# Decaying a delta rule's new values in ScalarE's eviction, in place of decaying its keys on GpSimd

**Profile.** How to read it: one execution, slowest core, us unless ns; L and a number is a source line. 1 busy time by engine, 2 the same in 40 slices (tenths; PEclk the granted TensorE clock), 3 DMA queues, 4 the chain that set the end, 5 groups by cost and what they waited for, 6 DMA issues and landing times. The chain is left out here.

```text
span 1477.5 us, 19136 instructions; the slowest of 8 cores (1464.6 to 1477.8 us)
## 1 busy us (share of the span) xinstructions
PE 1274.8 (86%) x7127; PEld 1091.0 (74%) x7127; DVE 854.2 (58%) x1716; ACT 593.5 (40%) x1397; POOL 270.9 (18%) x172
## 2 busy tenths in 40 slices
PE   2999999999999999994977869797988788886775
PEld 1788888888888888873846758677777777776655
DVE  5432255226522553245676887879787879797723
ACT  4344333443343334342234453636262534453322
POOL 1311112111211121103343321111111111111103
PEclk9999999999999999996979889999999989997778
DMA  7502211222113211214112221212121212121002
GB/s 205 87 29 60 58 43 38 42 58 54 41 29 72 59 31 42 45 44 136 57 58 52 56 74 32 69 33 68 33 59 42 54 33 68 33 69 26 11 29 86
DMA packets 75139, 81.77 MB, mean 55 GB/s; under 512 B 30848, under 2 KB 59656, under 8 KB 74792
## 3 DMA queue, kind: packets, MB, share of 16 engines
q1 hardware_dynamic: 75048, 80.55, 21.6%
HBM read 70.31 MB, written 10.22 MB: 55 GB/s over the span
## 5 line engine op out<-in xcount | busy, mean ns | idle before, releaser
L556 PE MATMUL bank<-h_hi,w_hi 128*128 128x512 f32 x672 | 275.7, 410 | 5.5 <-POOL w_lo L2087 5.5
L556 PE MATMUL bank<-h_hi,w_lo 128*128 128x512 f32 x672 | 265.5, 395 | 0.0
L556 PE MATMUL bank<-h_lo,w_hi 128*128 128x512 f32 x672 | 264.4, 393 | 0.0
L2087 POOL TENSOR_TENSOR w_lo<-w_raw,w_hi 128x1024 fp32r<-128x1024 f32 (+1 forms) x64 | 149.9, 2344 | 615.8 <-ACT w_hi L1728 615.8
L1168 DVE SCALAR_TENSOR_TENSOR arena<-bank,arena 128x384 f32<-128x384 f32 (+2 forms) x96 | 51.6, 538 | 250.7 <-PE bank L627 250.4
L556 PEld LDWEIGHTS bank<-h_hi,w_hi 128*128 128x128 f32 x672 | 128.0, 190 | 29.3 <-issue 6.2
L556 PEld LDWEIGHTS bank<-h_hi,w_lo 128*128 128x128 f32 x672 | 127.4, 190 | 28.1
L556 PEld LDWEIGHTS bank<-h_lo,w_hi 128*128 128x128 f32 x672 | 128.0, 190 | 22.8
L1728 ACT ACTIVATE w_hi<-w_raw 128x1024 fp32r<-128x1024 f32 (+1 forms) x88 | 89.9, 1025 | 73.0 <-PE bank L556 43.4
L1393 DVE SCALAR_TENSOR_TENSOR arena<-arena,conv_w 128x1024 f32<-128x1024 f32 (+1 forms) x96 | 108.0, 1125 | 2.9
L1765 ACT ACTIVATE arena<-bank 128x512 f32<-128x512 f32 (+1 forms) x96 | 50.3, 524 | 147.8 <-PE bank L639 147.4
(11 more groups left out here) (239 smaller groups left out, 2458.9 us busy)
## 6 DMA issues: line engine op xcount, KB each, us to landing
w_raw<-d_wA SPq DMA_DIRECT2D x40, 512.0 KB, 4.0
w_raw<-d_wB SPq DMA_DIRECT2D x40, 512.0 KB, 3.8
arena<-d_xT SPq DMA_DIRECT2D x16, 512.0 KB, 8.1
arena<-gate_rows SPq DMA_DIRECT2D x24, 256.0 KB, 6.5
arena<-xch SPq DMA_DIRECT2D x8, 528.0 KB, 4.6
xch<-arena SPq DMA_DIRECT2D x4, 528.0 KB, 7.0
xch<-arena SPq DMA_DIRECT2D x8, 264.0 KB, 5.6
arena<-bias_copies SPq DMA_DIRECT2D x16, 128.0 KB, 6.9
```

What stands on the lines that cost most here:

```text
L556: mm = pe.matmul(ps_proj[n][:, :], wt, ht, start=(r == 0), stop=(r == per - 1))
L2087: pool.tensor_tensor(w_lo[:, b, 0:n], w_raw[:, b, 0:n], w_hi[:, b, 0:n].bitcast(F32), ALU.subtract).then_inc(w_lo_done, 1)
```

**Starting point.**

- time, median of 3 runs: 1482.83 us (1479.93 to 1483.69)
- profiled execution, its own time: 1479.61 us
- span of its slowest core (core 5): 1477.8 us
- spans of all cores: 1464.6 to 1477.8 us
- TensorE matmul busy: 1274.8 us (86%)
- VectorE busy: 854.2 us (58%)
- ScalarE busy: 593.5 us (40%)
- GpSimd busy: 270.9 us (18%)
- mean granted TensorE clock, core 5: 0.934

**Task.**

```python
q = l2_normalize(q) * DK ** -0.5
k = l2_normalize(k)
g_last = gc[..., -1]
k_dec = kc * jnp.exp(g_last[..., None] - gc)[..., None]

def step(state, xs):
    qk_i, qd_i, w_i, u_i, kd_i, gl_i = xs
    v_new = u_i - jnp.einsum('bhcd,bhde->bhce', w_i, state)
    out = jnp.einsum('bhcd,bhde->bhce', qd_i, state) + jnp.einsum('bhcs,bhse->bhce', qk_i, v_new)
    state = state * jnp.exp(gl_i)[..., None, None] + jnp.einsum('bhcd,bhce->bhde', kd_i, v_new)
    return state, out
```

**Change tried.** The keys are no longer decayed. ScalarE evicts the new values a second time, scaled by the decay of each token (for the backward direction, by decay times beta over the squared norm, a new factor that VectorE makes per head), into `v_dec`; the state's increment is the product of the plain turned keys and `v_dec`. The turned keys are held twice, by the head's parity. The unscaled or beta-scaled `v_new` is now evicted after the `v_dec` of both directions, and for the backward direction only where an attention product reads it. A head has 18 such evictions where it had 12.

```diff
@@ -74,8 +74,8 @@
 
 GSGN, EG, KDX, EGL, NBETA, COEF, BETA = range(7)
 
-NORM, R2, RBETA, NB_FWD, NB_BWD, COEF_R2, BETA_R2 = range(7)
-TOKEN_STEPS = 7
+NORM, R2, RBETA, NB_FWD, NB_BWD, COEF_R2, BETA_R2, KDX_R2 = range(8)
+TOKEN_STEPS = 8
 O_STEPS = 6
 NK = 7
 CONV_OF = (1, 0, 2)
@@ -291,6 +291,7 @@
         state = take(DIRS, P)
         rhs = take(DIRS, P)
         v_new = take(DIRS, P)
+        v_dec = take(DIRS, P)
         orms = take(OWN_CH)
         q_eps = take(2, OWN_CH)
         raw_q = take(OWN_WIN)
@@ -299,11 +300,9 @@
         raw_end = used[0]
         z_silu = take(2, OWN)
         sq_q = raw_q[:, 0:OWN]
-        kdec_f = take(IN_CH - 1, P)
-        kdec_b = take(NC, P)
         vv_f = take(IN_CH, P)
         vv_b = take(NC, P)
-        nat_k = take(NC, P)
+        nat_k = take(2, NC, P)
         cv_q = take(OWN)
         kT2 = take(2, NC, P)
         qT = take(IN_CH, P)
@@ -461,7 +460,6 @@
         second_out = sem("second_out")
         fin_made = sem("fin_made")
         fin_out = sem("fin_out")
-        kdec_done = sem("kdec_done")
         osq_step = sem("osq_step")
         orms_done = sem("orms_done")
         oscaled = sem("oscaled")
@@ -473,9 +471,9 @@
         qkt_back = sem("qkt_back")
         orms_inv = sem("orms_inv")
         rows_copied_out = sem("rows_copied_out")
-        ks_made, qs_made, qs_out, r_out, vn_made, vn_out, ds_made, od_made, st_out = (
+        ks_made, qs_made, qs_out, r_out, vn_made, vn_out, vd_out, ds_made, od_made, st_out = (
             [sem(f"{n}{d}") for d in range(DIRS)]
-            for n in ("ks_made", "qs_made", "qs_out", "r_out", "vn_made", "vn_out", "ds_made", "od_made", "st_out"))
+            for n in ("ks_made", "qs_made", "qs_out", "r_out", "vn_made", "vn_out", "vd_out", "ds_made", "od_made", "st_out"))
 
 
         W_FREE = 2
@@ -960,7 +958,7 @@
                 pe.wait_ge(fin_out, G0 + UNIT_GROUPS)
                 pe.wait_ge(vv_out, h + 1)
                 pe.wait_ge(vb_out, h * 2 + 2)
-                pe.wait_ge(kdec_done, h * 2 + 2)
+                pe.wait_ge(nat_out, h * 2 + 2)
                 kT = kT2[:, h % 2, :, :]
 
 
@@ -996,13 +994,14 @@
                                   start=True, stop=True).then_inc(vn_made[d], 1)
                     fill(i, 1)
                     for d, c in ends(i):
-                        pe.wait_ge(vn_out[d], turns(h, d) + i + 1)
                         if i < LAST[d]:
-                            pe.matmul(psum[6 + d][:, P:2 * P], (kdec_f, kdec_b)[d][:, c, :], v_new[:, d, :],
+                            pe.wait_ge(vd_out[d], moves(h, d) + i + 1)
+                            pe.matmul(psum[6 + d][:, P:2 * P], nat_k[:, h % 2, c, :], v_dec[:, d, :],
                                       start=True, stop=True).then_inc(ds_made[d], 1)
                     for d, c in ends(i):
                         if c < IN_CH:
                             own = c % OWN_CH
+                            pe.wait_ge(vn_out[d], h * IN_CH + (i if d == FWD else i - OUT_CH) + 1)
                             pe.matmul(o_bank[:, own * P:(own + 1) * P], qkt[:, unit_of(c, d), :], v_new[:, d, :],
                                       start=(i == 0), stop=(d == BWD and c < OWN_CH),
                                       skip_group_check=True).then_inc(od_made[d], 1)
@@ -1421,6 +1420,9 @@
                                   ALU.mult).then_inc(token_step, 1)
                 dve.tensor_tensor(t[:, BETA_R2, :], gate_h[:, BETA, BWD, :], t[:, R2, :],
                                   ALU.mult).then_inc(token_step, 1)
+                dve.wait_ge(token_step, T + 5)
+                dve.tensor_tensor(t[:, KDX_R2, :], gate_h[:, KDX, BWD, :], t[:, BETA_R2, :],
+                                  ALU.mult).then_inc(token_step, 1)
 
 
             def token_norms(h):
@@ -1428,7 +1430,7 @@
                 T = h * TOKEN_STEPS
                 dve.wait_ge(rn_sqrt, h + 1)
                 dve.tensor_tensor(t[:, NORM, :], t[:, NORM, :], t[:, RBETA, :], ALU.mult).then_inc(token_step, 1)
-                dve.wait_ge(token_step, T + 6)
+                dve.wait_ge(token_step, T + 7)
                 dve.tensor_tensor(t[:, RBETA, :], t[:, RBETA, :], gate_h[:, BETA, FWD, :],
                                   ALU.mult).then_inc(token_step, 1)
 
@@ -1873,9 +1875,10 @@
 
             def take_keys(h, half):
                 act.wait_ge(nat_turned, h * 4 + (half + 1))
-                if h:
-                    act.wait_ge(kdec_done, h * 2)
-                act.activation(nat_k[:, 4 * half:4 * half + 4, :], psum[half].rearrange("p (c t) -> p c t", c=4),
+                if h > 1:
+                    for d in range(DIRS):
+                        act.wait_ge(ds_made[d], moves(h - 1, d))
+                act.activation(nat_k[:, h % 2, 4 * half:4 * half + 4, :], psum[half].rearrange("p (c t) -> p c t", c=4),
                                ACT.Copy)
                 for c in range(4):
                     n = 4 * half + c
@@ -1977,12 +1980,17 @@
                                            scale=gate_h[:, EG, d, c:c + 1]).then_inc(qs_out[d], 1)
                     for d, c in ends(i):
                         act.wait_ge(vn_made[d], turns(h, d) + (i + 1))
-                        if d == BWD:
+                        if i < LAST[d]:
+                            act.activation(v_dec[:, d, :], psum[4 + d][:, 0:P], ACT.Copy,
+                                           scale=(gate_h[:, KDX, FWD, c:c + 1],
+                                                  tokens(h)[:, KDX_R2, c:c + 1])[d]).then_inc(vd_out[d], 1)
+                    for d, c in ends(i):
+                        if d == FWD:
+                            act.activation(v_new[:, d, :], psum[4 + d][:, 0:P],
+                                           ACT.Copy).then_inc(vn_out[d], 1)
+                        elif c < IN_CH:
                             act.activation(v_new[:, d, :], psum[4 + d][:, 0:P], ACT.Copy,
                                            scale=tokens(h)[:, BETA_R2, c:c + 1]).then_inc(vn_out[d], 1)
-                        else:
-                            act.activation(v_new[:, d, :], psum[4 + d][:, 0:P],
-                                           ACT.Copy).then_inc(vn_out[d], 1)
                     if more > 1 and i == OUTER_DECAYS_AT:
                         decays(h + 2, IN_UNITS, OUT_CH)
                     if more and i == SILU_V_AT:
@@ -2111,7 +2119,6 @@
 
 
             def front(h, fill):
-                gate_h = head_gates(h)
                 pool.wait_ge(low_done, h * 2 + 2)
                 if h:
                     pool.wait_ge(fin_out, h * UNIT_GROUPS)
@@ -2129,14 +2136,6 @@
                 if fill and h == 0:
                     for i in range(2, 4):
                         split(B0 + 4 * (h + 1) + i, i % 2)
-                pool.wait_ge(nat_out, h * 2 + 2)
-                for d, kdec in enumerate((kdec_f, kdec_b)):
-                    n = kdec.shape[1]
-                    if h:
-                        pool.wait_ge(ds_made[d], moves(h, d))
-                    pool.tensor_tensor(kdec, nat_k[:, 0:n, :],
-                                       gate_h[:, KDX, d, 0:n].unsqueeze(2).broadcast_to([P, n, P]),
-                                       ALU.mult).then_inc(kdec_done, 1)
                 if fill and h == 0:
                     split(B0 + 4 * (h + 1) + 4, 0)
                 if h + 1 < DH:
```

**Effect.** Run time went down by 0.74%.

The changed kernel took 1468.51 us (median of 5 runs, 1467.08 to 1475.05), the kernel before 1481.35 us beside it. The ratio is 0.9926, with a 95% interval of 0.9897 to 0.9954: 0.74% faster, which is 11.0 us of 1481.35 (6.8 to 15.3). The forecast of 1474.7 us (1470 to 1480.5) started from 1482.83 us, the median of the first three executions; by the ratio, that becomes 1471.9 us. Some executions are over 1.5% longer than the fastest of their kernel or show one die with a lower granted clock and over 1% longer than the other; the ratios leave them out, and a median that counts them is called a median of all.

What follows compares the result with a forecast made beforehand. The prediction took TensorE, VectorE and the inverse's DRAM round trip to bind in turn within a head. Its terms, 10.7 - 1.2 - 1.4 = 8.1 us, taken from 1482.8, gave about 1474.7 us, range 1470 to 1480.5.

Steps and rivals of the forecast that it cites:

- The main cause: In a head's substitution, GpSimd's 1.90 us key decay makes a VectorE instruction take 1.86 us where it takes 0.33 elsewhere.
- The gain per head: With the decay gone, VectorE's standstill of 1.53 us goes from each of seven heads: 10.7 us.
- The first head: Its front runs beside dense projections, so no gain was counted there.
- The added evictions: Six more per head on ScalarE; cost 0.2 us on each of about six early steps in two last heads: 1.2 us.
- The new factor: The new eight-column factor on VectorE and its wait cost about 0.2 us in seven heads: 1.4 us.
- The other side: 48 evictions on ScalarE's chain cost 14.4 us, 2 us of VectorE's gain remains: 1495 us; slower by over 0.3%: 0.05.

**Why the prediction was right, and which of its terms were off.**

**The main cause.** The kernel is 0.74% faster because VectorE no longer stands still while GpSimd decays the keys. The changed kernel takes 0.9926 of the time before. With those multiplications put back into it, their result unread, it took 1.0038; with the same multiplications issued at the start of the loop instead, where VectorE was waiting anyhow, 0.9968; with GpSimd clearing memory at the old place, 0.9926. The prediction named this cause: in a head, the multiplication of 1.90 us held a VectorE instruction of 0.33 us for 1.86 us, and both TensorE's next product and the chain of waits hung on it. One detail was misread: the multiplication starts after the last backward state product, in the last step but one of the loop, and not after the last forward one. The forecast does not rest on it.

**The gain per head: right, to about 0.1 us.** It was put at 1.53 us in each of seven heads, 10.7 us. The loops of steps became shorter by 1.4 us in six heads and by 1.7 us in the seventh, 10.0 us in the seven (a part of the 1.7 is the granted clock: between cores that stood at 0.60 before and 0.61 after in that loop the gain is 1.1 to 1.3 us). The hold itself is 1.53 us on every core, and the prediction left out the small multiplication, which held another instruction by 0.30 us in six heads; why 1.4 of these 1.8 us came back is not shown. Moving only the multiplications from their old place to the start of the loop was worth 10.4 us of the whole time by the two ratios, and 12.8 us on the cores with an undisturbed clock.

**The first head: missed.** The prediction counted nothing there, since that head's front (the work ahead of its loop) runs beside dense projections. TensorE's being busy was the wrong thing to look at: the substitution on VectorE runs there without a gap for 28 us and ends in the store that the inverses wait for, so that whatever holds VectorE comes out at the end. Two instructions were held by 2.1 us in sum, and the inverses of head 0 came 2.3 us sooner after the change (863.3 against 865.6 us, mean of 8 cores). With the multiplications back they came at 865.6 us again.

**The added evictions: over-sized.** 1.2 us was put on the two last heads, which have no filler products, as 0.2 us in about six steps in all. In the last head of core 5 the first steps are 3.27 us apart before and 3.30 after (1407.73 to 1411.00 us, 1399.02 to 1402.32 us), and a later one 3.05 in both. At an equal granted clock of 0.85 its whole loop took 24.17 us before and 24.26 after. A scaled eviction that stands in for an unscaled one costs 0.09 us by its length, and most of it is covered by the other direction's; the plain one behind it does not show in the step. So the last head's share was about 0.1 us and not 0.6. In the heads with filler products no price was put on it, and none was measured apart.

**The new factor: right in size where it can be read.** It was put at 0.2 us in each of seven heads, on VectorE's chain just before the lower triangles. Core 5, before and after:

```profile
1190.80 0.16 DVE L1422 TENSOR_TENSOR arena<-arena 128x8 f32<-128x8 f32 x1
1190.87 0.68 DVE L1516 TENSOR_TENSOR arena<-arena,bank 128x512 f32<-128x512 f32 x1
```

```profile
1190.29 0.16 DVE L1421 TENSOR_TENSOR arena<-arena 128x8 f32<-128x8 f32 x1
1190.48 0.17 DVE L1424 TENSOR_TENSOR arena<-arena 128x8 f32<-128x8 f32 x1
1190.57 0.68 DVE L1518 TENSOR_TENSOR arena<-arena,bank 128x512 f32<-128x512 f32 x1
```

From the start of the instruction that was the last factor before (line 1422, now 1421) to that of the large addition it is 0.07 us before and 0.28 after: 0.21 us for an instruction whose own work is eight columns, since it waits for its predecessor's result. The stretches from the inverses to the loops grew by 1.5 us in sum, at nearly the same mean clock (0.926 and 0.925 in the second to the seventh head).

**The sum.** Forecast -8.1 us, measured -11.0 (-6.8 to -15.3), so the interval holds the forecast and the 2.9 us between them may in part be noise. Over the mean spans of the cores it is -13.0: loops -10.4, head 0's inverses -2.3, inverses to loops +1.5, loops to inverses -1.3, the rest -0.5. The terms that were off with a known size are the first head, 2.3 us put at nothing, and the evictions, 0.5 us too much in the last head (the seventh head's share cannot be read apart); the 1.3 and 0.5 us of the last two stretches were not forecast, and their cause is open.

**The other side.** The strongest case against the forecast was that 48 added evictions fall on the chain at 0.3 us each and the freed time is spent on other waits, 1495 us. With the second eviction and the factor taken out again the kernel was faster by 0.0030 of the time or by 2.3 us of the mean span, not by 14.

**Not settled.** All three kernels in which GpSimd got work back have longer stretches from the inverses to the loops: 187.8 us with the multiplications back, 187.2 with them issued early and 185.9 with the clearing, against 184.3 in the changed kernel and 182.8 before. They have three more waits on a semaphore per head in common, but their mean granted clock in the second to the seventh of these stretches is lower too: 0.909, 0.912 and 0.917, against 0.925 and 0.926. Fitted over the 48 stretches of the kernel before, 0.01 of clock goes with 0.22 us of one stretch; by that estimate the clock makes 2.1, 1.7 and 1.1 us of the 3.5, 2.9 and 1.6 us. No run separated the waits from the clock. The 0.4% by which the kernel with the multiplications put back is slower than the kernel before is of this kind too: on cores with a clock of 0.927 or more its mean span is 1.5 us longer, 0.1%.

**What to carry to other kernels.**

Before work is shifted away from a nearly idle engine, look at what its instructions do to the others while they run: GpSimd was busy 18% of the time, and its time as such was worth nothing (with 1.39 us of clearing at the same place the ratio stayed at 0.9926), but one instruction of 1.90 us held VectorE's chain in each of seven heads. Search the trace for instructions of one line and shape whose longest duration is far above the median (0.36 us against 1.86 for one line of the substitution, all its shapes), and lay the other engine's timeline beside them. Where the work cannot go, its place can be changed: at the start of the loop, where VectorE waits for products, the multiplications held nothing. In the first head the same place in the program fell beside convolutions with two inputs in SBUF, and two of these took 4.56 us in place of 2.60. Nor is this the last of such holds: after the change, GpSimd's splits of weights still stretch two instructions of head 0's substitution from 0.26 and 0.40 us to 2.35 and 2.46 (core 5). What moving them would give was not tried.

**What the runs showed of the hardware.**

**Which pairs of instructions hold each other.** Beside a multiplication or subtraction of GpSimd, a VectorE instruction with two inputs in SBUF stood still until it ended; beside a memset of GpSimd it did not (1.86 against 0.32 us for the same shape). From 780 us on, in all six traces and on all cores, 1643 VectorE tensor_tensor instructions with both inputs in SBUF ran beside nothing of GpSimd but memsets, and none was over 0.02 us longer than its median. An instruction with one of its two inputs in PSUM did not wait either: 611 tensor_tensor instructions of that kind started beside a tensor_tensor of GpSimd, and none was over 0.01 us longer. Before, core 5, GpSimd's split of weights beside the addition of line 1494, which takes its usual 0.69 us:

```profile
872.50 2.35 POOL L2087 TENSOR_TENSOR w_lo<-w_raw,w_hi 128x1024 fp32r<-128x1024 f32 x1
...
873.90 0.69 DVE L1494 TENSOR_TENSOR arena<-arena,bank 128x512 f32<-128x512 f32 x1 [1.33 <-PE bank L905]
```

This is the rule of the Trainium skill, page "SBUF — State Buffer", section "Who interferes with whom": a VectorE instruction with two SBUF inputs contends with a GpSimd instruction that reads SBUF, and not with one that only writes it, and the one that comes second waits for the whole of the first. By that rule each of the three cases comes out as measured. The same section says that a tensor_scalar can run in a mode that takes two ports, and then contends with GpSimd, whichever is issued first blocking the other. A case that fits it is here too, in head 0's front. After the change, core 5:

```profile
819.79 2.41 POOL L2095 TENSOR_TENSOR w_lo<-w_raw,w_hi 128x1024 fp32r<-128x1024 f32 x1 [6.58 <-ACT w_hi L1730]
822.12 1.40 POOL L2125 MEMSET arena<- 128x1536 f32 x1
...
822.02 2.04 DVE L1388 TENSOR_SCALAR arena<-arena,conv_w 128x1024 f32<-128x1024 f32 x1
```

The tensor_scalar of line 1388 takes 0.75 us at this size elsewhere. Here it comes while a split of weights ends and the memset of 1.40 us stands behind that, and it waits for both. So it did on 46 of the 48 cores of the six traces (2.02 to 2.05 us). On the two others the same three instructions come in the same order, and the memset loses: it takes 1.97 us, and VectorE's instruction 0.74. One of them is core 7 of the kernel without the second eviction and the factor:

```profile
820.02 2.40 POOL L2086 TENSOR_TENSOR w_lo<-w_raw,w_hi 128x1024 fp32r<-128x1024 f32 x1 [6.58 <-ACT w_hi L1726]
822.36 1.97 POOL L2116 MEMSET arena<- 128x1536 f32 x1
...
822.26 0.74 DVE L1387 TENSOR_SCALAR arena<-arena,conv_w 128x1024 f32<-128x1024 f32 x1
```

**The price of a scale on ScalarE.** An eviction of 128x128 from PSUM took 275 ns plain and 366 ns with a scale per partition from SBUF. Two scaled ones in a row took 0.63 us together, so about 0.1 us of the second overlaps the first.

**The granted clock moves a stretch by more than the change does.** The same stretch from the inverses to the loop, with nearly the same instructions, before, core 0, in the second and the fourth head (stretch, length, busy and counts of PE, PEld, DVE, ACT and POOL, PEclk, DMA share, GB/s):

```profile
940.50:963.20 22.70, 16.28 (x134) 15.10 (x134) 19.60 (x33) 14.07 (x40) 2.14 (x2) 1.00 0.30 68
1089.70:1115.60 25.90, 18.87 (x134) 17.93 (x134) 21.22 (x35) 14.91 (x41) 3.81 (x2) 0.87 0.20 56
```

At a granted clock of 1.00 (2.4 GHz throughout) it took 22.7 us, at 0.87 (a part of it at 1.2 GHz) 25.9 us. Over 48 such stretches of the kernel before (8 cores, the second to the seventh head) length and clock go together with a correlation of -0.89. A difference of 1 us in one head of one core therefore says nothing; the loops, at 0.91 to 0.94 in nearly all of the first six heads, are the steadier ruler.
